# Emitting the next stage's feature maps between the steps of the current tile

**Profile.** The page is one execution under the profiler, slowest core; times in us unless marked ns, Lnnn a source line. Parts: engine busy times, 40 slices in busy tenths (PEclk is TensorE's granted clock), DMA queues, the critical chain, the costliest instruction groups (busy, mean ns, idle before and its releaser), DMA issues.

```text
span 3613.8 us, 45625 instructions; the slowest of 8 cores (3588.2 to 3613.8 us)
## 1 busy us (share of the span) xinstructions
PE 2481.2 (69%) x13696; PEld 1384.4 (38%) x13696; DVE 1480.6 (41%) x2927; ACT 1007.8 (28%) x1982; POOL 934.4 (26%) x817
## 2 busy tenths in 40 slices
PE   0332655656556575635688888988898888989961
PEld 0121444645445364512463333333343333333320
DVE  0134445455454444434234443344333443344344
ACT  0201233232332323212233332233222332222222
POOL 1332111101110111012104433344334443344234
PEclk9755767767777677778569999999999999998875
DMA  9011000000000002031302122221222212221201
GB/s 123 9 48 52 7 1 7 1 7 7 1 7 1 7 7 1 2 79 47 57 1 36 21 33 36 36 36 18 36 36 36 32 22 36 36 36 19 35 18 79
DMA packets 123772, 99.74 MB, mean 28 GB/s; under 512 B 29520, under 2 KB 104272, under 8 KB 123504
## 3 DMA queue, kind: packets, MB, share of 16 engines
q0 software_dynamic: 94240, 65.69, 13.0%
q1 hardware_dynamic: 29296, 31.14, 3.5%
HBM read 148.88 MB, written 15.65 MB: 46 GB/s over the span
## 4 chain that ended last, share of the span: by engine, by line
PE 48%; DVE 16%; issue 12%; POOL 11%; ACT 7%; DMA 3%; another core or an unknown queue 2%; DVEq 1%; ACTq 0%; POOLq 0%; SPq 0%
PE psf L196 46%; POOL y_acc L208 8%; DVE cacc L216 3%; DVE y_acc L216 3%; DMA xb<-x_p 1%; PE psf L199 1%; DVE cacc L212 1%; PE psb L199 1%; DVE hT L208 1%; POOL Stm L208 1%; DVE PTe L208 1%; DVEq L108 1%; DMA w_out_bf<-w_out 1%; DVE stats L1316 1%
## 5 line engine op out<-in xcount | busy, mean ns | idle before, releaser
L208 POOL TENSOR_TENSOR y_acc<-y_acc,acct 128x512 f32<-128x512 f32 x448 | 554.8, 1266 | 1115.4 <-ACT acct L205 942.7
L196 PE MATMUL psf<-wd,hT 128*128 128x512 bf16 (+1 forms) x2176 | 536.3, 389 | 231.9 <-DVE y_acc L216 174.2
L216 DVE SCALAR_TENSOR_TENSOR y_acc<-psf,comb,y_acc 128x512 f32<-128x512 f32 (+1 forms) x640 | 457.1, 747 | 289.8 <-POOL y_acc L208 234.2
L196 PE MATMUL psf<-mix_all,wg 128*128 128x512 bf16 (+1 forms) x2560 | 522.6, 348 | 0.0
L196 PE MATMUL psf<-mix_all,wu 128*128 128x512 bf16 (+1 forms) x2560 | 521.3, 348 | 0.0
L208 DVE TENSOR_TENSOR hT<-psf,sgt 128x512 bf16<-128x512 f32 (+1 forms) x320 | 191.5, 598 | 710.6 <-PE psf L196 703.0
L205 ACT ACTIVATE acct<-psf,comb 128x512 f32<-128x512 f32 x448 | 307.6, 687 | 403.4 <-POOL y_acc L208 222.4
L196 PEld LDWEIGHTS psf<-wd,hT 128*128 128x128 bf16 (+1 forms) x2176 | 191.3, 99 | 564.7 <-issue 412.1
L205 ACT ACTIVATE sgt<-psf 128x512 f32<-128x512 f32 (+1 forms) x320 | 167.1, 522 | 745.0 <-PE psf L196 743.2
L196 PEld LDWEIGHTS psf<-mix_all,wg 128*128 128x128 bf16 x2560 | 222.4, 99 | 264.1 <-issue 50.7
L196 PEld LDWEIGHTS psf<-mix_all,wu 128*128 128x128 bf16 x2560 | 222.7, 99 | 250.7 <-issue 36.9
(11 more groups left out here) (375 smaller groups left out, 2729.2 us busy)
## 6 DMA issues: line engine op xcount, KB each, us to landing
wg<-w_gate POOLq DMA_DIRECT2D x32, 512.0 KB, 7.7
wu<-w_up POOLq DMA_DIRECT2D x32, 512.0 KB, 9.6
wd<-w_down POOLq DMA_DIRECT2D x32, 512.0 KB, 11.4
xf<-x_p SPq DMA_DIRECT2D x16, 512.0 KB, 3.5
y_p<-ob SPq DMA_DIRECT2D x16, 512.0 KB, 2.6
w_in_bf<-w_in POOLq DMA_DIRECT2D x8, 706.0 KB, 35.2
ng_s<-S_f SPq DMA_DIRECT2D x2, 2048.0 KB, 9.1
xb<-x_p POOLq DMA_DIRECT2D x16, 256.0 KB, 5.0
```

Of the source, the lines that this page charges most:

```text
L196: return self.op("pe", lambda E: E.matmul(out, lhsT=lhsT, rhs=rhs, start=start, stop=stop), r, w, inc)
L208: return self.op(e, lambda E: E.tensor_tensor(out=out, in0=in0, in1=in1, op=op), r, w)
L216: return self.op(e, lambda E: E.scalar_tensor_tensor(out=out, in0=in0, scalar=scalar, in1=in1, op0=op0, op1=op1), r, w)
```

**Old kernel.**

- time, median of 2 runs: 3594.6 us (3593.61 to 3595.58)
- profiled execution: its time / its span: 3614.99 us / 3613.8 us
- spans of the 8 cores: 3588.2 to 3613.8 us
- granted TensorE clock, mean by core: 0.819 to 0.831
- busy: PE, DVE, ACT, POOL: 69%, 41%, 28%, 26% of the span

**Task.**

```python
def hybrid_layer(x, ...):
    proj = x @ w_in
    q, k, v, qkv_g, z, a, b = jnp.split(proj, [...], axis=-1)
    ...
    o_attn = swa_prompt(q, k, v, attn_sinks)         # window 128, rotary on a quarter of each head
    o_gdn, new_s, new_conv = gdn_mixer(qkv_g, z, a, b, conv_buf, s0, chunk, ...)
    mix = jnp.concatenate([o_attn, o_gdn], axis=-1) @ w_out
    ...                                              # layer norm, top-2 experts of 32, layer norm

def gdn_mixer(...):
    qkv, new_buf = causal_conv(qkv_raw, conv_buf, conv_w)   # 4 taps, then silu
    qg, kg = l2_normalize(q part), l2_normalize(k part)
    ...
    o, s_new = gated_delta_rule(qg, kg, vg, g, beta, s0, chunk)   # needs (I + m)^-1 per chunk
    return gated_rms_norm(o, z, norm_w), s_new, new_buf
```

**Patch.**

`fm` and `tile` become generators: `yield` statements divide `fm` into 18 steps (two transposed blocks of x, twelve chunks, two z gates, two halves of the normalisation), and `tile` gets 11 yields. `interleave` emits one step of `fm(st + 1)` at each yield of `tile(st, 1)`, and what is left of `fm` once the tile has been emitted. Tile 0 of each stage, fm(0) and the last stage are emitted as before. No instruction is added, removed or altered; their order changes.

```diff
 def fm(st):
     for j in range(ST // 128):
         ...                       # load xb, transpose
         S.cp("act", xTs[...], ...)
+        yield
     for c in range(12):
         ...                       # project, copy to gT, convolve, silu
+        yield
     for j in range(ST // 128):
         ...                       # z gate
+        yield
     ...
     for half in range(2):
         ...                       # square, column sums, Ln, Exp, multiply
+        yield
 def tile(st, j):
     ...
     S.cp("act", knv[:], ...)
+    yield
     ...                           # tm_qkv, rotary
     S.cp("act", qT[:], ...); S.cp("dve", kTc[:], ...)
+    yield
     for jk in range(2):
         ...                       # scores, Exp, mask, values
+        yield
     ...                           # gates, Pm, PmT, Qm
+    yield
     for k in range(NIT):          # NIT = 6
         ...                       # PE: Pm, PmT; copies; PE: Qm; add
+        yield
     ...                           # kbe, kdc, vb, state update, output
+def run(gen):
+    for _ in gen:
+        pass
+def interleave(main, side):
+    side_done = False
+    for _ in main:
+        if not side_done:
+            try:
+                next(side)
+            except StopIteration:
+                side_done = True
+    if not side_done:
+        run(side)
 NST = SEQ // ST
-fm(0)
+run(fm(0))
 for st in range(NST):
-    tile(st, 0)
+    run(tile(st, 0))
     if st + 1 < NST:
-        fm(st + 1)
-    tile(st, 1)
+        interleave(tile(st, 1), fm(st + 1))
+    else:
+        run(tile(st, 1))
```

**Outcome.** The kernel now needs 3.0% more time.

The changed kernel takes 3705.2 us (median; 3594.97 us before on the same chip). The ratio is 1.0303, with a 95% interval of 1.029 to 1.0317: 3% slower, 110 us, or some 16 us in each of the seven interleaved stages. Ratios leave out the runs in which the cores of one die showed a lower clock; medians include them, which makes them at most 3 us larger (without them 3702.5 us and 3593.7 here), but of the experiment with a plain copy the single run that is left is given.

The account below looks back on a forecast made before the run. Bound: a PE, ACT and DVE latency chain in the tile, VectorE's convolution in fm. About +40 us added, some 25 removed: +15 a stage, +105 in seven, shaded to +90; 3685 us, range 3605 to 3750.

Parts of the forecast that it names:

- A chunk in a Pm iteration makes one chain: Second tile's Pm iterations: copies, matmuls, convolution and silu in series, about 6 us against 2.8; +16 us for five chunks.
- Table loads: Chunks 0 and 1 among the Exps: convolution, silu and two loads of 1.28 us, issued only after the wait; +5.7 each.
- The transposes of x with their later load: Second tile: transposes wait for xb, as they do now for 2.6 us, and the second load is issued later; +6 us.
- the third chunk: Chunk 2 of fm, placed in the second tile, was to add 2.6 us.
- the delay of kbe: Second tile: chunk 8 delays kbe by 3.3 us.
- The further load behind the tile: One more table load in the tail, +1.3 us.
- about +40: All time added to the second tile by the interleaved steps, about +40 us a stage.
- Outside the tile: Serial fm block left: 7 us tile tail, 8 for three chunks, 10 for ACT's tail; 25.5 us, some 25 removed.
- the sum of +15 us: Net change per interleaved stage: about +40 us added to the tile, some 25 us removed from the serial block.
- the step from +105 to +90 us: Total over seven stages, shaded from +105 to +90 us because some of the waits should overlap.
- The prediction's first statement: TensorE does not bound this part, the prompt mixer stage of 153.5 us.
- The way to the other side: Silu and convolution fit tile gaps, some 25 us fall away, stage gains 10, about 3525 us; faster by over 2%: 0.08.

**Why the prediction was right.**

**The main cause.** The kernel became 3% slower (3705.2 us against 3595.0) because a silu that waits for VectorE's convolution was put into ScalarE's queue ahead of the tile's next copy or Exp. With the same steps in the same places and only each silu emitted one step later, so that it stands behind the tile's next work, the kernel took 3537.5 us: 168 us less than the changed kernel and 1.6% less than the one before. Interleaving as such was not at fault; one instruction of each step was in the wrong place. In the matrix iterations TensorE's clock is not the cause either: at a granted clock of 1.00 one took 5.7 to 5.8 us in the changed kernel, 2.8 before, and 3.6 with the late silu.

**"A chunk in a Pm iteration makes one chain": right.** The prediction joined copy, two matmul groups, gT copy, convolution and silu to about 6 us an iteration and +16 us for five chunks. The copies of Pm followed each other at 6.1 us on average (30.7 us in five) where they took 3.0 (15.0) before: +15.7. A lower granted clock in two of the iterations (0.73 and 0.76) makes about 2 us of the 30.7; before, the first iteration (3.8 us at 0.73) makes about 1 us of the 15.0, so that the clock has about 1 us of the +15.7. Each of these chunks had cost 2.8 us in the undivided block, so interleaving them gained nothing. The Trainium skill says in "PSUM — Partial Sum Buffer", section "Engine vs sequencer instructions", that ScalarE's and VectorE's queues are strictly first in, first out. The trace agrees: ScalarE was idle for 4.84 us ahead of a silu while matmuls finished whose copy stood behind it.

**Table loads: right.** The prediction charged a load of 1.28 us before and after each silu among the Exps, behind the wait and not hidden in it. The trace shows 5.87 us of idle time that the convolution ended, then 1.28 us of load, then the silu, then another 1.28 us ahead of the Exp. From the scores to the gates' sums the tile took 21.8 us instead of 8.5, +13.3 for the two chunks, where +11.4 was forecast. With a plain copy for the silu the 42 additional loads vanished and the kernel took 3657.1 us in a single run: by it they cost some 48 us of 110, about 1.1 us each. The Trainium skill gives, in "ScalarE: Activation LUTs", section "What ACT_TABLE_LOAD costs", about 1283 ns for a load and a further 1380 ns for a drain. The load agrees with the trace (1283 ns, mean of 63); the drain does not show, since the silu starts 0.01 us behind the load and the next load 0.01 us behind the silu; a switch cost 1.28 us here.

**The smaller terms.** The transposes of x with their later load gave +5.1 (+6 forecast), of which 1.35 are slower projection matmuls (5.14 us at a granted clock of 0.57, 3.79 at 0.78 before), the third chunk +3.6 (+2.6), the delay of kbe, the scaled keys that the state update needs, +3.6 (+3.3). The further load behind the tile (+1.3 forecast) lies outside the tile in the trace. The tile as a whole grew by 41.2 us; "about +40" was forecast, with some terms too small and some too large. Outside the tile 23.5 us stayed, 25.5 forecast, so that 27.4 us were removed and not 25.

**What was missed.** The sum had no term for the next stage's first tile. What is left of fm now stands directly ahead of it, and its transposes wait for the last normalisation: tile 0 went from 51.5 to 53.7 us, +2.2. With the whole fm block put behind the second tile, and nothing interleaved, the kernel took 3617.5 us, 0.6% more than before, so this loss of the lead alone is worth about 3 us a stage. That the sum of +15 us came out all the same is partly luck: the 2.2 us that it lacked and the 2.4 us that it removed too little cancel. And the step from +105 to +90 us, "since some of these waits should overlap", had no row behind it and led away from the result: 41.2 - 27.4 + 2.2 gives 16 us a stage, 112 in seven, against 110 measured, with nothing to take off. The prediction's first statement, that TensorE does not bound this part, does not hold in the matrix iterations: there PE was busy for 15.00 of 15.00 us before and for 17.88 of 18.08 us with the late silu. The forecast did not rest on it.

**The way to the other side.** The prediction's other case was that silu and convolution slip into gaps of the tile, 10 us gained a stage and 3525 us. In the order of the changed kernel they cannot, since the silu stands ahead of the tile's next work; with the silu emitted later they do. That kernel gained 8 to 9 us in the one stage read from the traces (144.9 against 153.5), took 3537.5 us in all, and its five iterations with a chunk each grew from 15.0 to 18.1 us, 0.6 us a chunk.

**What stays open.** The kernel with the late silu has also two table loads fewer a stage than the changed one, at most 2.6 of the 24 us by which it is faster; they were not taken apart. The stretch of its tile up to the attention scores was 2.3 us shorter as well (11.5 against 13.8), mostly because the projection matmuls took 3.13 us instead of 5.14, at a granted clock of 0.94 instead of 0.57; why the clock differed was not shown. And its tile is still 16.7 us longer than before (67.7 against 51.0), 7.9 of them between the attention scores and the gates' sums; what share of these the loads and the order on VectorE and PE have was not tested.

**What to carry to other kernels.**

When two independent streams are interleaved for engines that work in order, look at each step's last instruction on each engine: if it waits for another engine's long work, everything of the other stream emitted behind it waits too. Emit such a consumer one step later, behind the other stream's next work; here that turned the same interleaving from 3% slower into 1.6% faster. Count what the order changes besides: here function tables that alternate (six more loads a stage), and a producer that ends right ahead of its consumer.

**What the runs showed of the hardware that was not expected.**

With each silu emitted one step later, the five matrix iterations that carry a chunk followed each other at 3.6 us, where 4.1 had been expected from VectorE's work. That sum was too large: it charged VectorE with a copy to gT (0.42 us) in every iteration, and ScalarE makes every other one; the addition to Qm took 0.74 us and not 0.87. The windows over the five iterations, of the kernel before, the changed one, the one with a plain copy in place of the silu and the one with the late silu (stretch, its length, busy us and instructions of PE, PEld, DVE, ACT, POOL, then the granted clock, DMA share and GB/s):

```profile
1109.56:1124.56 15.00, 15.00 (x123) 14.81 (x123) 8.45 (x20) 3.72 (x10) 0.00 (x0) 0.93 0.00 1
```

```profile
1147.04:1177.76 30.72, 21.34 (x152) 19.42 (x152) 16.81 (x40) 5.87 (x20) 0.00 (x0) 0.89 0.00 1
```

```profile
1279.19:1312.19 33.00, 22.90 (x152) 20.43 (x152) 17.05 (x41) 5.88 (x20) 0.00 (x0) 0.84 0.00 1
```

```profile
1192.41:1210.49 18.08, 17.88 (x156) 16.87 (x156) 15.86 (x42) 6.75 (x20) 0.00 (x0) 1.00 0.01 1
```

With the late silu PE was busy for 17.88 of 18.08 us, so PE has next to nothing left there, and its clock was granted at 1.00. Where copies waited behind a silu or the plain copy in its place, PE was idle for about 2 us in each iteration and the clock was granted at 0.89 and 0.84 of full speed: part of the stretch ran at the lower of its two levels, 1.2 instead of 2.4 GHz. In the changed kernel the eight matmuls of a chunk took 1.04 us in three of the five iterations, 1.67 and 1.91 us in the two others. In the five iterations the lower clock cost the changed kernel about 2 us. Idle time and lower clock go together in these three kernels; that the waits caused it is not shown, and in the kernel before the clock was granted at 0.93 with PE busy for 15.00 of 15.00 us, its first iteration at 0.73.
